# Paged attention: the value pages are loaded by ScalarE's queue instead of GpSimd's

**Profile.** The page is one execution under the profiler, slowest core; times in us unless marked ns, Lnnn a source line. Parts: engine busy times, 40 slices in busy tenths (PEclk is TensorE's granted clock), DMA queues, the critical chain, the costliest instruction groups (busy, mean ns, idle before and its releaser), DMA issues. The chain is left out here.

```text
span 3299.7 us, 60303 instructions
## 1 busy us (share of the span) xinstructions
PE 3082.9 (93%) x22136; PEld 2831.1 (86%) x22136; DVE 1254.8 (38%) x2356; ACT 980.0 (30%) x1957; POOL 1046.2 (32%) x1073
## 2 busy tenths in 40 slices
PE   7999999999998899788999999999895999998997
PEld 6999999998896899555888767777695999998997
DVE  6433333234407232555111033333536433333335
ACT  5333333001201111345100144444245333332002
POOL 0444442333120121023111155554371444442331
PEclk9999999999998999989999999999997999999998
DMA  6222224221102212311111199999442222214212
GB/s 231 79 78 69 70 75 165 74 85 39 39 25 64 55 39 74 110 33 35 52 51 48 45 320 333 325 335 332 146 123 73 72 77 78 78 59 174 99 58 80
DMA packets 289046, 362.68 MB, mean 110 GB/s; under 512 B 19232, under 2 KB 204012, under 8 KB 287604
## 3 DMA queue, kind: packets, MB, share of 16 engines
q1 hardware_dynamic: 264148, 284.99, 26.8%
q0 software_dynamic: 24736, 75.52, 6.5%
HBM read 314.24 MB, written 46.20 MB: 109 GB/s over the span
## 5 line engine op out<-in xcount | busy, mean ns | idle before, releaser
L916 DVE TENSOR_TENSOR br<-br,u_b 128x272 f32<-128x272 f32 x440 | 184.4, 436 | 543.6 <-PE u_b L814 536.8
L814 PE MATMUL u_b<-x_parts,u_w_lo 128*128 128x272 f32 x1232 | 359.4, 292 | 0.0
L814 PE MATMUL u_b<-xc_hi_f,u_w_lo 128*128 128x272 f32 x1232 | 356.7, 290 | 0.0
L814 PE MATMUL u_b<-x_parts 128*128 128x272 f32 x1408 | 274.5, 294 | 31.7 <-DVE x_parts L359 11.9
L783 POOL TENSOR_TENSOR u_w_lo<-br,x_parts 128x512 fp32r<-128x512 f32 x126 | 163.3, 1318 | 327.0 <-ACT x_parts L835 327.0
L814 PEld LDWEIGHTS u_b<-x_parts 128*128 128x128 f32 x1408 | 226.0, 192 | 33.1 <-issue 32.5
L847 ACT COPY br<-u_b 128x272 f32<-128x272 f32 x352 | 126.3, 385 | 414.4 <-PE u_b L814 413.2
L814 PEld LDWEIGHTS u_b<-x_parts,u_w_lo 128*128 128x128 f32 x1232 | 235.8, 191 | 0.0
L814 PEld LDWEIGHTS u_b<-xc_hi_f,u_w_lo 128*128 128x128 f32 x1232 | 232.8, 189 | 0.0
L1099 DVE SCALAR_TENSOR_TENSOR br<-f_acc,br 128x1092 f32 x80 | 103.5, 1294 | 335.8 <-PE f_acc L214 323.0
L814 PE MATMUL u_b<-xc_hi_f,x_parts 128*128 128x272 f32 x704 | 203.6, 289 | 2.6 <-DVE br L916 2.6
(11 more groups left out here) (456 smaller groups left out, 7043.2 us busy)
## 6 DMA issues: line engine op xcount, KB each, us to landing
br<-cache_fox_k SPq DMA_DIRECT2D x256, 256.0 KB, 5.6
br<-cache_fox_v POOLq DMA_DIRECT2D x256, 256.0 KB, 5.5
hid_d<-br SPq DMA_DIRECT2D x44, 544.0 KB, 3.1
mem<-w_ffn_down SPq DMA_DIRECT2D x80, 256.0 KB, 2.8
mem<-w_out SPq DMA_DIRECT2D x24, 512.0 KB, 4.1
mem<-w_ffn_gate SPq DMA_DIRECT2D x11, 1024.0 KB, 5.6
br<-w_ffn_up SPq DMA_DIRECT2D x11, 1024.0 KB, 5.4
br<-w_ffn_gate SPq DMA_DIRECT2D x11, 1024.0 KB, 5.7
```

The lines of the kernel that those rows point to most:

```text
L814: mm = nc.tensor.matmul(dst, wt[q][:, k, :], src[:, q, k, :], start=(k == 0 and x == 0 and q not in (3, 6)), stop=(k == H - 1 and x == 2), ...
L916: nc.vector.tensor_tensor(c, c, bank[s][(1, 0, 1, 0, 0)[i]][:, 0:HB], ALU.add).then_inc(out, 1)
```

**Old kernel.**

| what | before |
|---|---|
| time, median of 3 runs | 3305.66 us (3303.11 to 3305.93) |
| the profiled execution: its time, its span | 3301.44 us, 3299.7 us |
| busy over the span: TensorE, VectorE, ScalarE, GpSimd | 3082.9, 1254.8, 980.0, 1046.2 us |
| value loads (GpSimd's queue), 256 of 256 KB | median 5.5 us from issue to landing, first 1897.9, last 2324.9 us |
| key loads (SyncE's queue), 256 of 256 KB | median 5.6 us to landing |
| 1950 to 2300 us: TensorE waiting for value loads | 2.6 us (weight loads) and 0.4 us (products) |
| 1950 to 2300 us: TensorE waiting for the exponentials | 5.7 us (weight loads) and 2.8 us (products) |

**Reference program.**

```python
past_k = cache_fox_k[page_table].reshape(db, past_len, H_F, D_F)
past_v = cache_fox_v[page_table].reshape(db, past_len, H_F, D_F)
...
s = jnp.einsum('bqhd,bkhd->bhqk', qi, k, preferred_element_type=F32) * scale
s = s + ci.astype(F32).transpose(0, 2, 1)[..., None] - ckT
s = jnp.where(kpos[None, :] <= qpos[:, None], s, -jnp.inf)
p = jax.nn.softmax(s, axis=-1)
return jnp.einsum('bhqk,bkhd->bqhd', p.astype(v.dtype), v)
```

**Patch.** The function `load_values` moves from GpSimd's program to ScalarE's, with page numbers loaded into ScalarE's registers. The first two groups are issued at the head of ScalarE's loop. Group u is issued in iteration `step_of(u - 2) + 2`, between the copies of the first and the second pair of key pages. GpSimd keeps a wait on the same count in the place of each load, so that its other loads stand where they stood.

```diff
-                def load_values(u):
-                    at = pages_of(g, u * QUAD, QUAD, mybir.EngineType.Pool)
-                    if u >= 2:
-                        pool.wait_ge(valued, 4 * (u - 1))
-                    for i in range(QUAD):
-                        s = u * QUAD % CH + i
-                        pool.dma_start(v_in[:, s, :], io["cache_fox_v"][at[i]].rearrange("t h d -> t (h d)")).then_inc(v_ok[s], 16)
-
...
                 bias(0)
-                load_values(0)
                 split_half(0, 0)
                 raw_half(0, 1)
-                load_values(1)
                 split_half(0, 1)
                 bias(1)
                 for u in range(2, NSEQ * NPG // QUAD):
-                    load_values(u)
+                    pool.wait_ge(valued, 4 * (u - 1))
...
+                def load_values(u):
+                    at = pages_of(g, u * QUAD, QUAD, mybir.EngineType.Activation)
+                    if u >= 2:
+                        act.wait_ge(valued, 4 * (u - 1))
+                    for i in range(QUAD):
+                        s = u * QUAD % CH + i
+                        act.dma_start(v_in[:, s, :], io["cache_fox_v"][at[i]].rearrange("t h d -> t (h d)")).then_inc(v_ok[s], 16)
+
+                refill = {step_of(u - 2) + 2: u for u in range(2, NSEQ * NPG // QUAD)}
+                for u in range(2):
+                    load_values(u)
                 for k in range(STEPS_ALL + 4):
                     u = quad_after(k)
                     if u is not None:
                         place(u, 0)
                         place(u, 1)
+                    if k in refill:
+                        load_values(refill[k])
                     if k >= PIECES + 1 and (k - 1) % PIECES == 0:
                         pair_weights((k - 1) // PIECES - 1)
                     gate_read(k)
```

**Predicted.** The prediction took TensorE to set the pace between 1900 and 2300 us. 0 to -3 us from fewer small waits and 0 to +8 us from gate-read steps gave about +2 us: 3307 us, range 3298 to 3326.

**After the run.** The kernel became slower: 3331.45 us (median of 5 runs, 3321.33 to 3334.47) against 3305.93 us (3303.11 to 3308.45), 25.5 us between the medians. The profiled execution took 3334.47 us, the longest of the five, with a span of 3332.6 us, 32.9 us longer than the span before.

The account below looks back on a forecast made before the run.

Parts of the forecast that it names:

- within 0.2%: Whole kernel: the time stays within 0.2%, chance 0.51, against 0.14 for faster and 0.35 for slower.
- TensorE sets the pace and the transfers cannot gain: 1900 to 2300 us: TensorE could give back only 8.4 us; DMA engines at 0.95 to 0.96, so another queue gains little.
- The size of ScalarE's work: ScalarE's program: 1.15 + 4 x 0.333 = 2.5 us a group, 62 groups, 155 us.
- It fits: ScalarE, 48% busy plus 36%: issues fall in a 2.47 us wait for key products, with 1.00 us slack before exponentials.
- 0 to +8 us from steps in which ScalarE also reads a gate: Gate-read steps in ScalarE's program: no slack is left there, costing 0 to +8 us.
- some 2 us later ... TensorE should hardly notice: Value loads: start some 2 us later, issued in 1.3 us instead of 2.3, buffers needed about two steps later.
- The rival for a slower kernel: ScalarE's issues jam behind SyncE's, exponentials late: TensorE loses 0.4 us in 62 groups, 25 us, 3331 us; slower had 0.35.

**Why the prediction was wrong.**

Forecast were 3307 us (3298 to 3326), with "within 0.2%" the likeliest; measured were 3331.45 us, 0.72% slower.

The main cause: ScalarE runs its program in order, and a value load keeps it for about 2.65 us (2101.07 to 2103.72 us in one group: 0.76 us until the first issue, in which the page numbers are loaded, then 1.89 us for four issues). Where others wait for what stands behind the load, TensorE loses. That is the case at two places. One is ahead of the pair weights (the factors that mix the two partial results of a finished sequence), for which VectorE's wait grew from 2.9 to 23.8 us. The other is ahead of the gate reads (ScalarE takes a finished gate product of the prompt out of PSUM) when the issue is held up. The loop has 72 steps, for each sequence one for its new tokens and eight for its quads; a step's interval runs from VectorE's extreme to the next. The two places made the intervals that end at the first quad of a sequence 14.0 us longer and those that end at the seventh 5.7 us, 19.7 us together, where the whole loop became 19.5 us longer. With the seven loads at the pair weights given back to GpSimd, the first-quad part fell from 14.0 to 6.0 us; with the gate-read loads given back too, both parts fell to 0.1 us in sum. The time fell by less, to 18.6 and 15.0 us above the kernel before (3320.5 and 3316.9 against 3302.0 us): with both places cleared, 10.6 us of waiting for late value pages came up at the end of each sequence, and the trace has 4 us of low clock behind the loop.

Point by point:

- **TensorE sets the pace and the transfers cannot gain: right.** A value page landed 5.4 us after its issue instead of 5.5, and relieving GpSimd gained nothing. The Trainium skill says the same of the transfers in "DMA: Bandwidth & Descriptors", section "Issuing engines are not separate DMA queues": transfers run on the same 16 DMA engines whichever engine starts them, and a second issuing engine saves only issue time. The trace agrees, 5.5 and 5.4 us.
- **The size of ScalarE's work: right, but by two misses that nearly cancel.** Estimated 2.5 us a group, 1.15 us for the page numbers and 1.33 us for four issues; measured 2.65 us, 0.76 and 1.89 us.
- **"It fits": the step that failed.** The prediction took 2.47 us of idle time ahead of the copies, plus 1.00 us ahead of the exponentials, from one iteration and let it stand for all 62 groups. In 39 of 70 intervals it is true, to within 0.05 us. The pair weights were not priced at all, though they stand directly behind the load in the diff. VectorE waits for them in the middle of its in-order program: 23.8 us instead of 2.9 us, and 8.0 of the 14.0 us on the intervals that end at a first quad went when the load ahead of them was taken away. The engine's share of busy time (48% before, and an estimated 36% added) says nothing on this. With the loads behind the pair weights and ahead of the gate read, the steps with gate reads lost 8.5 us; with the same loads moved behind the gate read, and no byte or issue changed, they lost 48.5 us, an estimated 9 us of it by a lower clock, and the kernel took 3352 us instead of 3324.5 us.
- **"0 to +8 us from steps in which ScalarE also reads a gate": right in kind, too small.** The steps with gate reads cost roughly 10 to 12 us: 6.0 us left at the first quad with the pair weights out of the way, and 3.9 to 5.7 us at the seventh. At the seventh quad they lose when the issue is held up: four of the eight intervals grew by 1.1 to 1.5 us, those with four issues in 3.2 to 3.7 us instead of some 1.9 us. In one such iteration four issues took 3.68 us, and TensorE then waited 1.44 us for a copy.
- **Loads "some 2 us later ... TensorE should hardly notice": too optimistic.** They started 1.7 us later in the median, as estimated, but TensorE's wait for values in its products grew from 0.9 to 4.1 us. When ScalarE kept only the 34 groups with no one waiting behind them, this wait was 9.0 us, at the end of each sequence, where the products of the seventh quad come after the shortest step.
- **The rival for a slower kernel gave 3331 us, and that was the time by luck; its sum was wrong.** It spread 0.4 us over each of 62 groups, 25 us; in truth the loop lost 19.5 us, fifteen steps 22.6 us and the others together minus 3.2 us, and the rest came from outside the loop. Jammed issues and late exponentials, its mechanism, are a part; the pair weights were not in it.

What stays open: 10.1 us of the profiled execution's 32.9 us lie behind the loop, 6.9 us of them in the last 72 products, at a granted clock of 0.50 (the 1.2 GHz level; weight loads of 0.333 us in the median, 0.192 us before). In seven other traces, of the kernel before and of the six variants, these products were slow in three and took the 11.3 us of the kernel before in four, among them the variant that lost most in the loop (3352 us). So this part does not go with the loads on ScalarE; what brings it about, and how often it came in the runs without a trace, is not known. The split between the pair weights and the gate reads is from one profiled execution of each kernel, and the two do not simply add: with the pair weights alone held up, by ten small copies of ScalarE in the kernel before, the intervals at the first quad grew by only 3.0 us, and 8.6 us came two steps later, where TensorE waited for GpSimd's split weights (3316.45 against 3305.02 us).

**What to carry to other kernels.**

A DMA issue moved to an engine with 50% idle time is priced by what stands behind it in that engine's program and who waits for that, step by step, not by the engine's share. Look up every kind of iteration, above all the rare ones at the end of a sequence, before one iteration's slack is multiplied. Best is a place just ahead of a wait that the engine has anyway and that is longer than the issue with its hold-ups; here that held in most steps and failed at two kinds of place.

**What the runs showed of the hardware that was not expected.**

- An issue on a hardware queue has a long tail: 0.339 us in the median and 2.19 us at the longest on ScalarE, so a group of four took 1.83 to 3.68 us. ScalarE starts no other instruction meanwhile (2105.98 to 2111.59 us in one case: two copies, then 3.68 us of issues, then the gate read). The Trainium skill, "Perfetto Trace Analysis", section "DMA Instruction — HWDGE (DVE, Sync)", says that the profiled time of such an issue includes the wait for a descriptor generator that two sequencers share. That cannot be all of it here: with SyncE alone issuing on hardware queues in this stretch, the longest was still 1.375 us in the kernel before, and 1.531 us with the values on SyncE too.
- Loading four page numbers cost ScalarE a gap of 0.75 us in the median ahead of the first issue, more than two issues; no instruction in the profile counts it as busy.
- A wait of TensorE can come with a lower clock. With the loads behind the gate read, the granted clock fell to 0.50 (the 1.2 GHz level) for 3.4 us five times, each time during or within 2 us after a wait of 2.0 to 2.5 us for ScalarE's copies; the intervals with such a fall grew by 3.7 to 4.0 us, the other eighteen at the same kinds of step by 1.4 to 2.1 us.
